# The first input chunk of a convolution taken token tile by token tile, and its tiles turned and scaled by one product

## The chip, the cores and the metric

The kernel runs on one core of a Trainium2 chip. The metric is the device time of one launch in microseconds. Before the change it was 2068.19 us, the median of three runs (2065.84 to 2072.87). The profiled execution took 2066.58 us, of which the trace covers 2064.8 us.

The engines are TensorE (PE in the rows; its weight loads are PEld), VectorE (DVE), ScalarE (ACT), GpSimd (POOL) and SyncE (SP, which only issues transfers here). Each takes its own instructions strictly in the order written, and the engines meet only through semaphores. All the matrix work below is float32.

## The reference

A trunk of two layers over 1024 tokens of 1024 features: layer 0 mixes tokens by stick-breaking attention, layer 1 by a causal convolution module, and each is followed by a mixture of experts (MoE). The change lies where layer 0's MoE ends and layer 1's convolution module begins:

```python
        x = x + g2[:, None, :] * moe_ffn(h, ...)            # end of layer 0
        h = modulate(rms_norm(x, norm1_g[layer]), sh1, sc1) # start of layer 1

def rms_norm(x, g):
    y = xf * lax.rsqrt(jnp.mean(xf * xf, axis=-1, keepdims=True) + NORM_EPS)
    return (y * g.astype(jnp.float32)).astype(x.dtype)

def conformer_conv_module(h, w_in, b_in, w_dw, b_dw, ln_g, ln_b, w_out, b_out):
    u = h @ w_in + b_in
    u = u[..., :D] * jax.nn.sigmoid(u[..., D:])
    u = lax.conv_general_dilated(u, w_dw, ..., padding=[(CONV_WIDTH - 1, 0)], feature_group_count=D) + b_dw
    u = jax.nn.silu(layer_norm(u, ln_g, ln_b))
    return u @ w_out + b_out
```

The convolution has 31 taps and works on each feature by itself.

## The kernel before

**Tiles.** The 1024 tokens are 8 tiles of 128; `xtile(t)` holds tile t with its tokens on the 128 partitions. The 1024 features are 8 chunks of 128. The convolution wants features on the partitions and tokens along the row, so the normalised rows have to be turned. The turned rows, 8 chunks by 1024 tokens, are `hT`. The convolution stage goes through the tokens in two halves, h = 0 with the first five tiles (640 tokens, `FIRST` = 5) and h = 1 with the last three (384 tokens).

**Lead-in, one tile after another.** `combine(0, t)` (VectorE, L1309 and L1311) adds a tile's two gathered expert rows to x. ScalarE squares and sums the tile (L660) and takes the root (L666). `norm_scale(2, t)` (VectorE) takes the reciprocal of the root (L988) and multiplies the tile by it into one of four buffers `hbuf` (L999, 128x1024). `turn(2, t)` (TensorE, L1471) turns the eight 128x128 blocks of that buffer into a pair of banks of the accumulator memory `ps`; a pair holds one tile, and `turn_bank` says which. `norm_keep(2, t)` reads the turned tile out, with the layer's scale and shift, into `hT`: chunks 0 to 3 on ScalarE (L673), chunks 4 to 7 on VectorE (L1005). VectorE's loop over t is `combine(0, t)`, `norm_scale(2, t-1)`, `norm_keep(2, t-2)`, in this order. ScalarE's is square and root of t, then `norm_keep(2, t-2)`.

**Input products.** `gated_input(i, part)` (TensorE, L1720) makes chunk i of h @ w_in for one half of the tokens: part 0 is the gates, part 1 the values, i = 0 to 7 the chunks for h = 0 and i = 8 to 15 those for h = 1. One part at h = 0 is 16 products with 320 tokens in each. `gate(i)` (ScalarE, L832) takes the sigmoid of the gates; `gated(i)` (VectorE, L1338) multiplies it with the values into `u_all`. There are three pairs of banks for the parts of successive chunks, so that product i (from i = 2 on) waits for `gated(i - 2)`.

**Convolution.** VectorE takes 11 of the 16 chunk halves, with 31 instructions to each (L1374 for the first tap, L1376 for the others). The instructions `gated(1)` to `gated(15)` are put between them at places fixed in a table, `GATED_AT`; `gated(0)` stands ahead of all of them. TensorE takes the other five halves (`sum_taps`, L1757) and turns finished chunks back (`turn_chunk`, L1739), in places fixed by two more tables. What follows is layer norm (L1347 its statistics on VectorE), the projection (`project_out`, L1792) and layer 1's MoE.

**Order around the change.** TensorE: tiles 0 to 4 turned; `turned(2, 4)`, a wait until tile 4 is in `hT`; gates of chunk 0; tiles 5 and 6 turned; values of chunk 0; tile 7 turned; a wait until it is in `hT`; then chunk after chunk. ScalarE has `gate(0)` behind `norm_keep(2, 4)`. VectorE ends the lead-in with `norm_keep(2, 6)` and `norm_keep(2, 7)`, then clears a border and folds a small table (L1330, L1331), and then takes `gated(0)` and the first tap. The weights of the input products come from SyncE's queue into the three slots of `ring`; from the fourth load on, a slot is refilled when a product counter is reached. GpSimd's queue builds tables for `sum_taps` after the fold.

## Time and profile before

| | |
|---|---|
| median of three runs | 2068.19 us |
| the profiled execution | 2066.58 us, span 2064.8 us |
| PE busy | 1904.0 us, 92% of the span |
| DVE busy | 1182.1 us, 57% |
| ACT busy | 483.3 us, 23% |
| POOL busy | 303.1 us, 15% |
| lead-in, first combine to the first convolution tap | 1162.98 to 1219.23 us |
| convolution taps on DVE | 1219.23 to 1521.56 us |

The busy shares are averages over stages with quite different limits. For this change the trace is read in three stretches: the lead-in, the convolution and what comes behind the last tap. In each the question is which engine never stands idle.

### The profile page before, as it was taken

The numbers are of one execution on the slowest core, as the hardware profiler recorded it, in microseconds if no ns is written. First come the engines' busy times: TensorE is split into PE (matmuls) and PEld (weight loads), VectorE is DVE, ScalarE is ACT, GpSimd is POOL, SyncE is SP. The second block draws the span as 40 slices with busy tenths as digits, with TensorE's granted clock in tenths as the row PEclk, the third lists the DMA queues.
The fourth block names the chain that finished last, engine by engine and source line by source line (L and its number), as shares of the span: only waits on it lengthen the run. The fifth ranks groups of instructions, "written<-read, shape, count | busy, mean of one in ns | idle before, by whom it ended". The sixth has DMA issues, their size and how long they took to land.

```text
span 2064.8 us, 49936 instructions
## 1 busy us (share of the span) xinstructions
PE 1904.0 (92%) x19736; PEld 1182.4 (57%) x19736; DVE 1182.1 (57%) x2101; ACT 483.3 (23%) x1017; POOL 303.1 (15%) x464
## 2 busy tenths in 40 slices
PE   6999999999999959999999489999899699999990
PEld 3444444445666636777777367655444477777770
DVE  4548500478899953333333569999995433333336
ACT  3110100456777730000000230000535000000002
POOL 0001120000000012222222400000001122222223
PEclk9999999799999979999999689999999799999995
DMA  9557520100530089768985703043106899954456
GB/s 395 222 204 290 199 62 0 42 11 24 199 125 6 16 337 369 258 253 295 370 333 206 292 1 108 2 122 107 52 0 243 306 408 407 336 202 173 174 174 259
DMA packets 122780, 391.43 MB, mean 190 GB/s; under 512 B 23841, under 2 KB 44961, under 8 KB 118433
## 3 DMA queue, kind: packets, MB, share of 16 engines
q1 hardware_dynamic: 72720, 303.48, 38.7%
q0 software_dynamic: 21904, 66.99, 9.0%
q10 hardware_dynamic: 28032, 19.17, 3.1%
q8 instruction: 95, 1.56, 0.3%
q14 instruction: 29, 0.23, 0.0%
HBM read 337.33 MB, written 47.49 MB: 186 GB/s over the span
## 4 chain that ended last, share of the span: by engine, by line
PE 85%; DVE 8%; DMA 4%; ACT 1%; issue 1%; SPq 0%; POOL 0%; ACTq 0%; DVEq 0%; POOLq 0%
PE ps L1668 24%; PE ps L1678 12%; PE ps L1720 10%; PE ps L1494 9%; PE ps L1605 5%; PE ps L1549 5%; PE ps L1563 4%; PE ps L1576 4%; PE ps L1588 4%; DVE kv L1376 3%; PE ps L1792 3%; DMA kv<-in_w_ada 2%; PE ps L1757 1%; DVE pbuf L1060 1%; DMA kv<-in_w_gate_up 1%
## 5 line engine op out<-in xcount | busy, mean ns | idle before, releaser
L1668 PE MATMUL ps<-kv,hT 128*32 128x256 f32 x5504 | 386.8, 379 | 1.3 <-DMA kv<-in_w_gate_up 1.3
L1668 PEld LDWEIGHTS ps<-kv,hT 128*32 128x32 f32 x5504 | 240.9, 110 | 63.3 <-issue 1.9
L1376 DVE SCALAR_TENSOR_TENSOR kv<-kv,cols 128x640 f32<-128x640 f32 (+1 forms) x330 | 266.2, 807 | 11.2
L1249 DVE TENSOR_TENSOR hT<-hT,modc 128x256 f32<-128x256 f32 x146 | 62.1, 425 | 332.7 <-PE ps L1668 332.6
L1720 PE MATMUL ps<-hT,ring 128*128 128x320 f32 (+1 forms) x768 | 225.9, 455 | 6.3 <-ACT hT L673 6.3
L1494 PE MATMUL ps<-hT,ring 128*128 128x512 f32 x512 | 223.3, 597 | 1.2 <-DVE hT L1040 1.2
L788 ACT ACTIVATE hT<-ps 128x128 f32<-128x128 f32 x146 | 40.5, 277 | 741.6 <-PE ps L1668 741.6
L1073 DVE TENSOR_TENSOR_SCAN pbuf<-hT 128x128 f32<-128x128 f32 (+7 forms) x128 | 173.1, 1353 | 47.0 <-ACT hT L730 46.7
L1720 PEld LDWEIGHTS ps<-hT,ring 128*128 128x128 f32 x768 | 146.5, 192 | 82.3 <-ACT hT L673 6.9
L1494 PEld LDWEIGHTS ps<-hT,ring 128*128 128x128 f32 x512 | 97.2, 191 | 125.2 <-issue 123.3
L1668 PE MATMUL ps<-ring,hT 128*32 128x256 f32 x2560 | 151.0, 387 | 13.0 <-DVE hT L1249 11.4
L587 POOL DMA_INDIRECT hT<-h_rows,idx_now x150 | 146.1, 974 | 112.6 <-POOL idx_now L599 109.9
L1668 PE MATMUL ps<-hT 128*32 128x256 f32 x1280 | 146.0, 379 | 0.0
L1261 DVE TENSOR_TENSOR hT<-ps,bcC 128x256 f32<-128x256 f32 x146 | 61.9, 424 | 124.6 <-PE ps L1678 124.6
L1668 PEld LDWEIGHTS ps<-ring,hT 128*32 128x32 f32 x2560 | 101.5, 112 | 54.3 <-issue 15.9
L1678 PE MATMUL ps<-kv,hT 128*32 128x256 f32 x2112 | 127.8, 379 | 1.5 <-DVE hT L1257 1.5
L599 POOL COPY idx_now<-slot_tok 128x1 int32 x146 | 48.2, 330 | 449.7 <-DVE hT L1243 449.6
L1668 PEld LDWEIGHTS ps<-hT 128*32 128x32 f32 x1280 | 92.3, 110 | 37.3
L1792 PE MATMUL ps<-ring,hT 128*128 128x512 f32 x256 | 112.5, 593 | 0.0
L1549 PE MATMUL ps<-ring,hT 128*128 128x512 f32 x256 | 110.0, 592 | 0.0
L1060 DVE SCALAR_TENSOR_TENSOR pbuf<-kv,cond,pbuf 128x512 f32<-128x512 f32 x140 | 105.3, 752 | 5.0
L730 ACT ACTIVATE hT<-ps 128x128 f32<-128x128 f32 (+7 forms) x128 | 84.6, 661 | 94.7 <-PE ps L1566 88.8
(254 smaller groups left out, 2387.5 us busy)
## 6 DMA issues: line engine op xcount, KB each, us to landing
kv<-in_w_gate_up SPq DMA_DIRECT2D x136, 512.0 KB
kv<-in_w_ada SPq DMA_DIRECT2D x20, 2048.0 KB, 7.8
ring<-in_w_gate_up SPq DMA_DIRECT2D x80, 512.0 KB
kv<-in_w_down SPq DMA_DIRECT2D x48, 512.0 KB
ring<-in_w_down SPq DMA_DIRECT2D x40, 512.0 KB
hT<-in_w_gate_up SPq DMA_DIRECT2D x40, 512.0 KB
expert_rows<-hT ACTq DMA_DIRECT2D x584, 32.0 KB
ring<-in_w_in SPq DMA_DIRECT2D x32, 512.0 KB, 12.1
```

The costliest lines, as they stand in the source:

```text
L587: pool.indirect_dma_start(out=xg[u], out_offset=None, in_=h_dram[l].rearrange("t (q d) -> (t q) d", q=QUARTERS), in_offset=bass.IndirectOf ...
L730: nc.scalar.activation(omega[:, u, 0:w], z_of(p, u)[:, 0:w], ACT.Sigmoid, scale=-HD ** -0.5).then_inc(omega_done, 1)
L1060: ins = V.scalar_tensor_tensor(ada_sum[k], vslot[u][:, 512 * c:512 * c + 512], cond[:, c:c + 1], ada_sum[k] if c else bias[:, u, :], ALU.m ...
L1073: V.tensor_tensor_scan(pbuf[:, u, D - w:D][:, ::-1], omega[:, u, 0:w][:, ::-1], omega[:, u, 0:w], 1.0, ALU.mult, ALU.bypass).then_inc(scan ...
L1376: ins = V.scalar_tensor_tensor(new, old, w_dw_c[:, c, k:k + 1], new, ALU.mult, ALU.add)
L1494: ins = mm(bank(qk_bank(cc) + half), ring[:, j % 3, D * q + P * c:D * q + P * c + P], hT[:, c, 512 * half:512 * half + 512], start=(c == 0 ...
L1549: ins = mm(bank(qk_bank(t) + half), hT[:, c, t * P:(t + 1) * P], ring[:, (4 + half) % 3, 512 * c:512 * c + 512], start=(c == 0), stop=(c = ...
L1605: ins = mm(wo_bank(qb, half), oTs[qb % 2][:, c, :], ring[:, half, 512 * c:512 * c + 512], start=(c == 0), stop=(c == DC - 1))
L1668: ins = mm(bank(0)[UNIT * q:UNIT * (q + 1), 0:2 * P], xT[:, c, :], wset[s][q // 2][:, 512 * c + 256 * (q % 2):512 * c + 256 * (q % 2) + 25 ...
L1678: ins = mm(bank(6)[UNIT * q:UNIT * (q + 1), 0:QUARTER], haT[:, UNIT * f:UNIT * (f + 1)], wdown[s][f][:, QUARTER * q:QUARTER * (q + 1)], st ...
L1720: ins = mm(bank((gates_bank, values_bank)[part](i) + b)[:, 0:w], ring[:, j % 3, 512 * k + P * (c % 4):512 * k + P * (c % 4) + P], hT[:, k, ...
L1792: ins = mm(out_bank(t, half), hT[:, c, t * P:(t + 1) * P], ring[:, (8 + half) % 3, 512 * c:512 * c + 512], start=(c == 0), stop=(c == DC - 1))
```

## The change

1. `norm_scale(2, t)` no longer multiplies the tile (128x1024). It multiplies the unit matrix by the tile's reciprocal roots (128x128), so that `hbuf` holds a diagonal matrix in its first 128 columns.
2. `turn(2, t)` no longer turns a scaled copy. It multiplies each 128x128 block of the unscaled `xtile(t)`, as weights, with that diagonal, and so turns and scales at once. These are eight ordinary products to a tile in place of eight transposes.
3. Chunk 0 at h = 0 is made tile by tile: `first_input(t, part)` takes eight products with the 128 tokens of tile t as soon as the tile is in `hT`. In a pair of banks three tiles lie in the first bank and two in the second, so `gate(0)` and `gated(0)` become two instructions each, of 384 and 256 tokens.
4. TensorE's order: each tile's gates part, the next tile's turn, the tile's values part, for tiles 0 to 4; then the gates of chunk 1, tile 6, the values of chunk 1, tile 7, and the wait for tile 7.
5. ScalarE takes `gate(0)` one step of its loop later, after the last tile's root and `norm_keep(2, 5)`.

```diff
-            return ... else 0 if t == TT - 1 else 2 * (t % 2)
+            return ... else 0 if t >= FIRST else 2 * (t % 2)
...
+        def first_column(t):
+            return P * t if t < 3 else 512 + P * (t - 3)
+
+        FIRST_PARTS = ((0, 3), (3, FIRST))
...
+                if i == 0:
+                    for t0, t1 in FIRST_PARTS:
+                        at = 512 * gates_bank(0) + first_column(t0)
+                        ins = nc.scalar.activation(usig[:, 0, P * t0:P * t1], ps[:, at:at + P * (t1 - t0)], ACT.Sigmoid,
+                                                   bias=b_in_c[:, 8:9])
+                    ins.then_inc(usig_done, 1)
+                    return
...
-                if t == FIRST + 1:
+                if t == FIRST + 2:
                     gate(0)
...
+                if n == 2:
+                    V.tensor_scalar(hbuf[t % 4][:, 0:P], ident[:, :], rstd[:, t:t + 1], None, ALU.mult).then_inc(h_made, 1)
+                    return
                 V.tensor_scalar(hrow(n, t), xtile(t), rstd[:, t:t + 1], None, ALU.mult).then_inc(h_made, 1)
...
-                    ins = nc.tensor.transpose(bank(turn_bank(n, t), 2)[:, c * P:(c + 1) * P],
-                                              hrow(n, t)[:, c * P:(c + 1) * P], ident[:, :])
+                    to = bank(turn_bank(n, t), 2)[:, c * P:(c + 1) * P]
+                    if n == 2:
+                        ins = mm(to, xtile(t)[:, c * P:(c + 1) * P], hbuf[t % 4][:, 0:P], start=True, stop=True,
+                                 skip_group_check=True)
+                    else:
+                        ins = nc.tensor.transpose(to, hrow(n, t)[:, c * P:(c + 1) * P], ident[:, :])
...
-            for t in range(FIRST):
-                turn(2, t)
-            turned(2, FIRST - 1)
+            def first_input(t, part):
+                pe.wait_ge(cv_loaded[part], 16 * PARTS)
+                turned(2, t)
+                to = ps[:, 512 * (gates_bank, values_bank)[part](0):][:, first_column(t):first_column(t) + P]
+                for k in range(DC):
+                    ins = mm(to, ring[:, part, 512 * k:512 * k + P], hT[:, k, t * P:(t + 1) * P],
+                             start=(k == 0), stop=(k == DC - 1), skip_group_check=True)
+                if t == FIRST - 1:
+                    ins.then_inc((gates_done, values_done)[part], 1)
...
-            gated_input(0, 0)
-            turn(2, FIRST)
+            turn(2, 0)
+            for t in range(FIRST):
+                first_input(t, 0)
+                turn(2, t + 1)
+                first_input(t, 1)
+            gated_input(1, 0)
             turn(2, FIRST + 1)
-            gated_input(0, 1)
-            turn(2, FIRST + 2)
-            turned(2, TT - 1)
             for i in range(1, 2 * DC):
                 if i >= 2:
                     pe.wait_ge(u_done, i - 1)
-                gated_input(i, 0)
+                    gated_input(i, 0)
                 pe.wait_ge(usig_done, i)
                 gated_input(i, 1)
+                if i == 1:
+                    turn(2, TT - 1)
+                    turned(2, TT - 1)
```

TensorE's program before, from the turn of tile 0 to the first chunk turned back (L1471 turns a tile, L1720 is an input product, L1739 turns a chunk back):

```order
L1471 MATMUL ps<-ident,pbuf 128x128 x16
L1471 MATMUL ps<-ident,bcA 128x128 x8
L1471 MATMUL ps<-ident,bcB 128x128 x8
L1471 MATMUL ps<-ident,pbuf 128x128 x8
L1720 MATMUL ps<-hT,ring 128x320 x16
L1471 MATMUL ps<-ident,pbuf 128x128 x8
L1471 MATMUL ps<-ident,bcA 128x128 x8
L1720 MATMUL ps<-hT,ring 128x320 x16
L1471 MATMUL ps<-ident,bcB 128x128 x8
L1720 MATMUL ps<-hT,ring 128x320 x64
L1739 MATMUL ps<-ident,kv 128x128 x5
```

The same program now, from the values of tile 2 (with the gates of tile 3 behind them) to the first chunk turned back (L1495 turns a tile, L1739 is the new product of one tile, L1753 is `gated_input`, L1772 turns a chunk back):

```order
L1739 MATMUL ps<-hT,ring 128x128 x16
L1495 MATMUL ps<-pbuf,xq 128x128 x8
L1739 MATMUL ps<-hT,ring 128x128 x16
L1495 MATMUL ps<-pbuf,xq 128x128 x8
L1739 MATMUL ps<-hT,ring 128x128 x8
L1753 MATMUL ps<-hT,ring 128x320 x16
L1495 MATMUL ps<-bcA,xq 128x128 x8
L1753 MATMUL ps<-hT,ring 128x320 x16
L1495 MATMUL ps<-bcB,xq 128x128 x8
L1753 MATMUL ps<-hT,ring 128x320 x32
L1772 MATMUL ps<-ident,kv 128x128 x5
```

The products of chunk 0 are spread between the turns; the turn of tile 7 (the row with bcB) had 32 products of 320 tokens ahead of it and now has 32 of 320 and 80 of 128.

VectorE's program before, from the last lead-in step that still follows a combine to the convolution (L988 and L999 are `norm_scale`, L1005 `norm_keep`, L1338 `gated(0)`):

```order
L1005 TENSOR_SCALAR hT<-ps,modc 128x128 x4
L988 RECIPROCAL rstd<-rstd 128x1
L999 TENSOR_SCALAR bcB<-xq,rstd 128x1024
L1005 TENSOR_SCALAR hT<-ps,modc 128x128 x8
L1330 MEMSET kv 128x8x30
L1331 TENSOR_REDUCE maskb<-ident 128x32
L1338 SCALAR_TENSOR_TENSOR kv<-ps,cols,kv 128x640
L1374 TENSOR_SCALAR kv<-kv,cols 128x640
```

The same place of VectorE's program now:

```order
L1020 TENSOR_SCALAR hT<-ps,modc 128x128 x4
L1000 RECIPROCAL rstd<-rstd 128x1
L1012 TENSOR_SCALAR bcB<-ident,rstd 128x128
L1020 TENSOR_SCALAR hT<-ps,modc 128x128 x8
L1345 MEMSET kv 128x8x30
L1346 TENSOR_REDUCE maskb<-ident 128x32
L1356 SCALAR_TENSOR_TENSOR kv<-ps,cols,kv 128x384
L1356 SCALAR_TENSOR_TENSOR kv<-ps,cols,kv 128x256
L1396 TENSOR_SCALAR kv<-kv,cols 128x640
```

Nothing moves on VectorE: `norm_keep` of tiles 6 and 7 still stands ahead of `gated(0)` and of the first tap.

## Rows read from the trace of the kernel before

**Rows 1.** The page, part 1: busy us, share of the span, instructions.

```profile
PE 1904.0 (92%) x19736; PEld 1182.4 (57%) x19736; DVE 1182.1 (57%) x2101; ACT 483.3 (23%) x1017; POOL 303.1 (15%) x464
```

**Rows 2.** Chain of waits, convolution and behind: start us, us, what.

```profile
1218.17 34.72 PE ps L1720 x128
...
1521.02 0.63 DVE kv L1376
1522.24 13.73 PE ps L1792 x32
```

**Rows 3.** DVE in 1219 to 1441.8 us, groups: busy us, mean ns | idle before.

```profile
L1376 DVE SCALAR_TENSOR_TENSOR kv<-kv,cols 128x640 f32<-128x640 f32 (+1 forms) x224 | 200.6, 895 | 7.5
```

**Rows 4.** Waits of DVE, 1219 to 1522 us: us in total, times, longest.

```profile
DVE bn_part L1347 <- ACT kv L848: 0.2, 1, 0.2
```

**Rows 5.** Timeline of PE behind the last tap: start us, us, instructions [idle before].

```profile
1521.70 0.55 PE L1739 MATMUL ps<-ident,kv 128*128 128x128 f32 x3 [1.59 <-DVE kv L1376]
```

**Rows 6.** Timeline, end of the lead-in, PE and DVE.

```profile
1193.69 11.65 PE L1720 MATMUL ps<-hT,ring 128*128 128x320 f32 x32 [4.71 <-ACT hT L673]
...
1205.18 1.04 PE L1471 MATMUL ps<-ident,pbuf 128*128 128x128 f32 x8
...
1206.92 8.78 PE L1720 MATMUL ps<-hT,ring 128*128 128x320 f32 x32
...
1215.54 1.04 PE L1471 MATMUL ps<-ident,bcB 128*128 128x128 f32 x8
...
1216.62 1.37 DVE L1005 TENSOR_SCALAR hT<-ps,modc 128x128 f32<-128x128 f32 x4 [5.54 <-PE ps L1471]
...
1218.33 0.87 DVE L1338 SCALAR_TENSOR_TENSOR kv<-ps,cols,kv 128x640 f32<-128x640 f32 x1
...
1219.23 1.57 DVE L1374 TENSOR_SCALAR kv<-kv,cols 128x640 f32<-128x640 f32 x1
```

**Rows 7.** Timeline of the lead-in, tiles 0 to 4, all engines.

```profile
1168.87 0.75 DVE L999 TENSOR_SCALAR pbuf<-xq,rstd 128x1024 f32<-128x1024 f32 x1
...
1169.68 1.97 PE L1471 MATMUL ps<-ident,pbuf 128*128 128x128 f32 x8 [17.29 <-DVE pbuf L999]
...
1172.17 1.06 ACT L660 ACTIVATE oT<-xq 128x1024 f32<-128x1024 f32 x1 [1.90 <-DVE xq L1311]
...
1173.56 1.48 ACT L673 ACTIVATE hT<-ps,modc 128x128 f32<-128x128 f32 x4
1174.19 1.27 DVE L1309 SCALAR_TENSOR_TENSOR xq<-kv,wts,xq 128x1024 f32<-128x1024 f32 x1
...
1176.70 0.15 DVE L988 RECIPROCAL rstd<-rstd 128x1 f32<-128x1 f32 x1
...
1178.84 1.27 DVE L1309 SCALAR_TENSOR_TENSOR xq<-kv,wts,xq 128x1024 f32<-128x1024 f32 x1
```

**Rows 8.** Weight loads (PEld) of float32 products, 128x128, timeline.

```profile
32.11 1.86 PEld L1462 LDWEIGHTS ps<-ones,kv 128*128 128x128 f32 x16 [0.84 <-issue]
...
757.35 0.55 PEld L1642 LDWEIGHTS ps<-kv,upper 128*128 128x128 f32 x2
757.79 0.54 PEld L1643 LDWEIGHTS ps<-kv,ones 128*128 128x128 f32 x2
```

**Rows 9.** DVE, one instruction of 128x128 between buffers: ns min/median/max.

```profile
L1319 DVE CAST lane<-iota_i x1: 215/215/215, 743.7 to 743.7; 128x128 f32<-128x128 int32 x1
```

**Rows 10.** Stretches: us, busy of PE, PEld, DVE, ACT, POOL; granted clock, DMA.

```profile
1185.00:1190.00 5.00, 1.97 (x8) 1.57 (x8) 4.93 (x9) 2.83 (x7) 0.00 (x0) 0.50 0.03 11
...
1194.00:1199.00 5.00, 5.00 (x10) 3.22 (x10) 2.17 (x4) 0.94 (x1) 0.00 (x0) 0.50 0.00 0
1199.00:1204.00 5.00, 5.00 (x19) 3.47 (x18) 0.00 (x0) 0.00 (x0) 0.00 (x0) 0.97 0.01 3
...
775.00:779.00 4.00, 3.92 (x40) 2.12 (x44) 0.87 (x2) 0.00 (x0) 2.14 (x3) 0.50 0.95 305
779.00:781.00 2.00, 1.89 (x32) 0.87 (x24) 0.05 (x1) 0.05 (x1) 0.00 (x0) 0.88 0.98 346
```

More of the change, by code:

```diff
@@ L270, in turn_bank @@
                 return 4 * (t % 2)
-            return (2, 4, 2, 4, 2, 0, 2, 0)[t] if n == 3 else (0, 2, 0, 2, 4, 2, 4, 2)[t] if n == 0 else 0 if t == TT - 1 else 2 * (t % 2)
+            return (2, 4, 2, 4, 2, 0, 2, 0)[t] if n == 3 else (0, 2, 0, 2, 4, 2, 4, 2)[t] if n == 0 else 0 if t >= FIRST else 2 * (t % 2)
         def logits_bank(l, half):
@@ L1337, in gated @@
                 at = CW - 1 + WIDTH[0] * h
+                if i == 0:
+                    for t0, t1 in FIRST_PARTS:
+                        src = 512 * values_bank(0) + first_column(t0)
+                        ins = V.scalar_tensor_tensor(u_all[:, 0, at + P * t0:at + P * t1], ps[:, src:src + P * (t1 - t0)],
+                                                     b_in_c[:, 0:1], usig[:, 0, P * t0:P * t1], ALU.add, ALU.mult)
+                    ins.then_inc(u_done, 1)
+                    return
                 V.scalar_tensor_tensor(in_parts(h, u_all[:, c, at:at + WIDTH[h]]), parts(h, values_bank(i)),
```

## The prediction, on record before the changed kernel ran

> **What bounds the kernel now.** I read the page's busy shares first: PE is busy 92% of the span and DVE 57% [rows 1]. Such a share says nothing about one stage, so I went on to the chain of waits. At the convolution it names PE's input products, and near the end DVE's taps, then PE's projection [rows 2]. A chain follows one engine at a time, so I asked the groups of DVE in the convolution. Within 222.8 us (1219 to 1441.8) DVE's taps stood idle 7.5 us in 224 steps, which is the small gap between neighbouring instructions [rows 3]. The only wait that DVE has for another engine from the first tap to the last is 0.2 us [rows 4]. PE on its side waits 1.59 us for the last tap [rows 5], and its projection follows at once [rows 2]. So both engines are full, but DVE is the one that never waits: what starts its taps later ends the kernel later by the same amount, and what lets PE run ahead is given back at the next wait for DVE.
>
> So the price of the change is one number: when DVE starts the first tap. Now it is 1219.23. The end of the lead-in shows what holds it there [rows 6]: tile 7's turn at 1215.54, `norm_keep` at 1216.62, `gated(0)` at 1218.33, the tap. PE's order sets it: from 1193.69 to 1216.6 PE hardly pauses. Before 1193.69 DVE sets the pace: one combine begins at 1174.19, the next at 1178.84, 4.65 us to a tile, and PE turns for 1.97 us of them [rows 7].
>
> **The change part by part.**
>
> *DVE's share.* The 128x1024 multiplication of 0.75 us [rows 7] becomes 128x128. No row shows that multiplication at this size; a copy of it took 0.215 us [rows 9], the reciprocal of one column 0.15 us [rows 7]. I take 0.2, the nearest row. That frees about 0.55 us in each tile, 4.4 us in all, if DVE still sets the pace. It doesn't, as the next sum shows, so I cost it at nothing beyond the first tile, whose turn comes 0.55 us earlier, at 1169.1.
>
> *A turn.* A transpose is one record in the trace, a float32 product two: `gated_input` issues 16 products to a part and shows 32 records, a turn issues 8 transposes and shows 8 [rows 6]. Records of 320 tokens follow each other every 0.27 us at full clock (8.78 / 32), 0.84 ns to a token, so 128 tokens take 0.108 us. The weight load must keep up: 16 loads of 128x128 from 32.11 us on take 1.86 us with the last one's tail, 0.11 us each [rows 8]. So a step is 0.11 us, a turn or a tile's part (16 records) 1.76 us at full clock, 3.5 us at half. A turn was 0.87 us at full clock: tiles 5 and 6 are both turned between 1205.18 and 1206.92 [rows 6]. Eight turns cost 7 us more.
>
> *Do load and product overlap?* The trace has no long series of 128-token products with new 128x128 weights. The nearest rows are two pairs at half clock, whose loads begin 757.35 and 757.79, 0.22 us to a load [rows 8]: twice 0.11, so load and product lie beside each other there. The bounds are 0.108 (product alone) and 0.22 us (load and product in turn) at full clock; I take 0.11, as these rows do, and make the upper side a rival.
> The Trainium skill speaks against the change here: "TensorE: Matmul & The Clock Gate", section "Back-to-back issue gap", says that in a stream of loads and products both together set the spacing, for 128 columns some 81 ns against 56 ns for the product alone. By this ratio a step would be an estimated 0.16 us and the kernel some 22 us slower; no row here shows it at full clock, and the half-clock rows disagree.
>
> *Chunk 0 by tile.* 32 + 32 records of 0.27 us were 17.2 us, and 10 parts of 1.76 us are 17.6: nothing gained in work. It gains by starting early. But the same work now stands ahead of tile 7, and so do both parts of chunk 1, 2 x 8.6 us, which stood behind it.
>
> *PE's new order, summed.* The turn of tile 0 starts at 1169.1, at half clock: granted 0.50 throughout the lead-in [rows 10], that is 1.2 GHz. 3.5 us: 1172.6. The gates of tile 0 wait for `norm_keep`. ScalarE has a square and root ahead of it, 1.4 us (1172.17 to 1173.56) from the end of tile 2's combine, which DVE begins at 1169.2 and which takes 2.5 us (1174.19 to 1176.70), and needs 1.48 [rows 7]: 1171.8 + 1.4 + 1.5, and PE goes on at 1174.8. From there it hardly waits: one tile's 3 x 1.76 = 5.3 us cover DVE's combine, reciprocal, diagonal and `norm_keep` (4.65 - 0.55 = 4.1 us). To tile 7's turn stand 10 parts and 7 turns, 17 x 1.76 = 29.9 us, and chunk 1, 17.2: 47.1 us, to 1221.9 at full clock. To this come the clock and small waits.
>
> *The clock.* Twice the trace shows PE going over to unbroken work at a granted 0.50. From 1193.69 PE works without a gap, and 1194 to 1199 is still at 0.50, the next stretch at 0.97; in the MoE 775 to 779 is at 0.50 and 779 to 781 at 0.88 [rows 10]. So 4.5 to 5.3 us of such work went at half speed, and half of that is lost: 2.2 to 2.7 us here. At the least nothing is lost (the first turn, 16 records without a gap, brings the clock up already). At the most the clock stays low until tile 2 or 3, as each tile waits for the last: 8 us. I take 2.3, and 0.2 us for waits at semaphores: tile 7's turn ends at 1224.4.
>
> *DVE again.* From the end of that turn, 1215.54 + 1.04 = 1216.6, to the first tap it took 2.65 us [rows 6]. `gated(0)` in two pieces adds one fixed cost, 0.2 us. The tap starts at 1224.4 + 2.85 = 1227.25, and 1227.25 - 1219.23 is **8.0 us later**.
>
> *What is hidden.* ScalarE loads its function table once and not three times here, and takes `gate(0)` at about 1206 when chunk 0 is done: PE asks for it only at the values of chunk 1, some 8 us later. PE's third chunk waits for `gated(0)`, 1227.3, where before it began at 1235.5, the middle of 34.72 us from 1218.17 [rows 2]: PE is 8 us ahead there and DVE 8 us behind. PE gives the lead back at the first chunk turned back. DVE ends that chunk 31 taps and one `gated` after its first tap, 32 x 0.93 us (208.1 / 224 [rows 3]): about 1249 before and 1257 now. PE came to it at 1252.9 and would now at 1244.6, so it waits some 12 us. From there it trails by some 4 us, less than DVE, so that no `gated` finds its product missing. GpSimd's tables wait for the fold, 8 us later, and are asked for past 1300. SyncE's refills hang on product counters, and so on PE's own progress; none is asked for earlier.
>
> *The sum.* The profiled execution took 2066.58 us, 1.6 below the median; 2066.6 + 8.0 = 2074.6 us, against the median **2076.2 us**.
>
> **The rivals.**
>
> *The clock comes up with the first turn.* Then 1221.9 + 0.2 + 2.85 = 1224.95, or 5.7 us later: 2073.9. For it: the turn of tile 0 is a product now and runs 3.5 us without a gap. Against: in the lead-in before, transposes in 1.97 of 5 us left it at 0.50 [rows 10], and behind this turn PE stands 2.2 us. The difference from no change could not be told; measurements of this kernel tell 0.3%, 6.2 us, from none.
>
> *Load and product overlap in part only.* There are 18 units of 16 records, 288 steps. Halfway between the bounds a step is 0.165 us: 288 x 0.055 = 16 us more, 24 us later, 2092; with no overlap at all 288 x 0.11 = 32 us more, 2108. For it: no row shows this form in a long series. Against it: the half-clock pairs [rows 8].
>
> *PE sets the convolution's end.* Then what counts is when PE begins the third chunk: 1227.3 in place of 1235.4, and the kernel is 8 us **faster**, 2060. For it: the chain names PE's products for the stage's beginning [rows 2]. It decides if DVE has 8 us of idle time somewhere between its first tap and its last; the waits show 0.2 us [rows 4], so I give it little.
>
> **How the numbers follow.** The forecast has 0.52, with its own range of 6.3 to 11 us later (2074.5 to 2079). The clock with the first turn has 0.27 (within 0.3%). Partial overlap, or a clock that stays low for several tiles, has 0.12 (slower). PE at the end has 0.09 (faster). So slower 0.64, same 0.27, faster 0.09. The range leaves out the faster case and the partial overlap. It goes from 2070, the early clock less half of the 7 us over which the three runs lie, to 2086, the clock low for several tiles (8 us lost in place of 2.3) and the same half.
>
> **What would show it.** In the profile after, the first tap near 1227 and the last near 1529.6, with DVE idle some 18 us behind `norm_keep` of tile 5, waiting for PE's turns of tiles 6 and 7; a turn at 1.76 us with 16 records; the clock full by about 1180; PE waiting some 12 us for the first finished chunk at about 1245. The prediction is wrong if the last tap comes no later than 1521.6, if the records of a turn follow each other at more than 0.12 us at full clock, or if something behind the last tap moves by other than the shift of that tap.

## The result, and the profile after

| | before | after |
|---|---|---|
| median of 16 runs each, us | 2068.31 | 2075.71 |
| ratio of the runs, 95% interval | | 1.0033 [1.0026, 1.0041] |
| profiled execution, us | 2066.58 | 2073.01 |
| its span, us | 2064.8 | 2071.2 |
| first tap of the convolution begins, us | 1219.23 | 1227.67 |
| PE's record behind the last tap begins, us | 1521.70 | 1528.84 |

The change makes the kernel about 7 us slower. The profiled execution is 6.43 us longer, and its difference is laid out by three moments: the first tap comes 8.44 us later, the last tap 7.14 us later, the end 6.4 us later.

The page of after, part 1, against [rows 1]. PE has 6 us more work in all, DVE 3 us less.

```profile
PE 1910.1 (92%) x19896; PEld 1195.4 (58%) x19896; DVE 1179.0 (57%) x2102; ACT 482.3 (23%) x1016; POOL 301.2 (15%) x464
```

Timeline of after, lead-in, against [rows 7] and [rows 6]: start us, us, instructions, in brackets the idle time ahead of them and what ended it. L1012 is the diagonal, L1495 a turn, L1739 a tile's part of chunk 0, L1753 a part of a later chunk.

```profile
1169.01 0.28 DVE L1012 TENSOR_SCALAR pbuf<-ident,rstd 128x128 f32<-128x128 f32 x1
...
1169.35 3.78 PE L1495 MATMUL ps<-pbuf,xq 128*128 128x128 f32 x16 [17.19 <-DVE pbuf L1012]
...
1174.82 3.75 PE L1739 MATMUL ps<-hT,ring 128*128 128x128 f32 x16 [1.69 <-ACT hT L678]
1178.37 2.13 PE L1495 MATMUL ps<-pbuf,xq 128*128 128x128 f32 x16
1180.33 3.83 PE L1739 MATMUL ps<-hT,ring 128*128 128x128 f32 x32
1184.00 1.95 PE L1495 MATMUL ps<-bcA,xq 128*128 128x128 f32 x16
...
1189.46 1.95 PE L1495 MATMUL ps<-bcB,xq 128*128 128x128 f32 x16
...
1214.34 8.78 PE L1753 MATMUL ps<-hT,ring 128*128 128x320 f32 x32
...
1222.95 1.95 PE L1495 MATMUL ps<-bcB,xq 128*128 128x128 f32 x16
...
1224.94 1.36 DVE L1020 TENSOR_SCALAR hT<-ps,modc 128x128 f32<-128x128 f32 x4 [9.04 <-PE ps L1495]
...
1226.65 0.99 DVE L1356 SCALAR_TENSOR_TENSOR kv<-ps,cols,kv 128x384 f32<-128x384 f32 x2
1227.67 1.45 DVE L1396 TENSOR_SCALAR kv<-kv,cols 128x640 f32<-128x640 f32 x1
```

A turn has 16 records now and takes 1.95 us at full clock, its last record's tail with it. From 1184.00 to 1189.46 PE does one tile without a gap: two parts and a turn, 48 records in 5.46 us, 0.114 us each. Tile 7's turn stands behind chunk 1 and ends 8.3 us later than before; DVE waits for it, and the first tap waits for DVE.

The granted clock of after (the column behind POOL's, 1.00 is 2.4 GHz and 0.50 is 1.2 GHz; against [rows 10]):

```profile
1170.00:1175.00 5.00, 3.31 (x16) 3.05 (x16) 3.96 (x9) 3.22 (x9) 4.07 (x4) 0.50 1.00 368
1175.00:1180.00 5.00, 5.00 (x30) 5.00 (x30) 2.37 (x4) 1.45 (x3) 2.48 (x4) 0.63 0.91 322
1180.00:1185.00 5.00, 5.00 (x46) 4.98 (x45) 4.20 (x8) 2.06 (x5) 0.10 (x1) 1.00 0.80 287
```

The first turn ran at 0.50 and did not bring the clock up; the first part, at 3.75 us, still ran at 0.50; full speed came during the second turn.

In the convolution, first DVE's waits for other engines (1206 to 1530 us: us in total, times, longest), then DVE's taps from 1227.6 to 1450.4 (busy, mean ns, idle), then PE's waits for DVE's finished chunks, from the timeline:

```profile
DVE hT L1020 <- PE ps L1495: 19.5, 2, 10.4
```

```profile
L1398 DVE SCALAR_TENSOR_TENSOR kv<-kv,cols 128x640 f32<-128x640 f32 (+1 forms) x224 | 199.5, 891 | 7.5
```

```profile
1257.59 1.33 PE L1772 MATMUL ps<-ident,kv 128*128 128x128 f32 x5 [12.35 <-DVE kv L1398]
1258.71 35.59 PE L1753 MATMUL ps<-hT,ring 128*128 128x320 f32 x128
1294.14 0.71 PE L1772 MATMUL ps<-ident,kv 128*128 128x128 f32 x5
...
1528.84 0.55 PE L1772 MATMUL ps<-ident,kv 128*128 128x128 f32 x3 [1.80 <-DVE kv L1398]
```

All of DVE's 19.5 us lie ahead of the first tap; between the first and the last it waits for nobody. The same 224 taps that took 200.6 us [rows 3] take 199.5. PE, the busier engine, gives its lead back at 1257.59 by standing idle, and waits again for the last tap as it did in [rows 5].

### The profile page after: what moved, and what is told of

Read it like the earlier page. It is cut to its first block, busy times and chain, and to the rows that moved or that the text cites. A ratio compares the mean times of both kernels' runs of the same rounds, so it can differ in the third digit from the quotient of the medians.

```text
span 2071.2 us, 50265 instructions
## 1 busy us (share of the span) xinstructions
PE 1910.1 (92%) x19896; PEld 1195.4 (58%) x19896; DVE 1179.0 (57%) x2102; ACT 482.3 (23%) x1016; POOL 301.2 (15%) x464
## 3 DMA queue, kind: packets, MB, share of 16 engines
q8 instruction: 96, 1.57, 0.3%
## 4 chain that ended last, share of the span: by engine, by line
PE 75%; DVE 18%; DMA 4%; issue 2%; ACT 1%; SPq 0%; POOL 0%; ACTq 0%; DVEq 0%; POOLq 0%
PE ps L1694 24%; DVE kv L1398 13%; PE ps L1704 12%; PE ps L1520 9%; PE ps L1631 5%; PE ps L1575 5%; PE ps L1589 4%; PE ps L1602 4%; PE ps L1614 4%; PE ps L1825 3%; PE ps L1739 1%; DVE pbuf L1075 1%; DMA kv<-in_w_gate_up 1%; PE ps L1753 1%; PE ps L1592 1%
## 5 line engine op out<-in xcount | busy, mean ns | idle before, releaser
L1753 PE MATMUL ps<-hT,ring 128*128 128x320 f32 (+1 forms) x704 | 206.7, 454 | 2.9 <-DVE kv L1356 2.9
L1753 PEld LDWEIGHTS ps<-hT,ring 128*128 128x128 f32 x704 | 133.4, 191 | 72.5 <-issue 5.4
L1520 PEld LDWEIGHTS ps<-hT,ring 128*128 128x128 f32 x512 | 97.2, 191 | 125.2 <-issue 123.6
L1694 PE MATMUL ps<-ring,hT 128*32 128x256 f32 x2560 | 151.1, 388 | 12.8 <-DVE hT L1264 11.2
```

The lines of the kernel that those rows point to most:

```text
L1520: ins = mm(bank(qk_bank(cc) + half), ring[:, j % 3, D * q + P * c:D * q + P * c + P], hT[:, c, 512 * half:512 * half + 512], start=(c == 0 ...
L1694: ins = mm(bank(0)[UNIT * q:UNIT * (q + 1), 0:2 * P], xT[:, c, :], wset[s][q // 2][:, 512 * c + 256 * (q % 2):512 * c + 256 * (q % 2) + 25 ...
L1753: ins = mm(bank((gates_bank, values_bank)[part](i) + b)[:, 0:w], ring[:, j % 3, 512 * k + P * (c % 4):512 * k + P * (c % 4) + P], hT[:, k, ...
```

## The experiments

The first four ask what sets the end, the next three what each part of the change costs, the last three how far the order can be mended. A time "behind the combine" counts from the start of the first combine of that trace (1162.98 us before, 1162.85 after), as the executions differ by a microsecond or two ahead of it.

**e6: DVE 8 us late, in the kernel before.** Eleven multiplications of 128x1024 ahead of `gated(0)`, written to a buffer that is free there.

```diff
+            for _ in range(11):
+                step(V.tensor_scalar(bcA[:, :], xtile(0), 1.0, None, ALU.mult))
             gated(0)
```

> The kernel before with some 8 us of idle work on VectorE (11 multiplications of 128x1024 by one, 0.75 us each) ahead of gated(0); nothing else is changed. Theory: the first tap comes 8 us later and the kernel with it: about 2076 us, ratio 1.004, as the changed kernel. Rival (TensorE's products): TensorE's third chunk would wait for gated(0) only until 1227, and it comes to it at 1235.5, so no change, ratio 1.000.

Measured: 1.0046 [1.0032, 1.006], 2080.02 us against 2068.62 of before beside it. The eleven instructions took 9.55 us, and the first tap came 65.9 us behind the combine, 9.6 later than before. PE's wait for the last tap, against [rows 5]:

```profile
1531.25 0.91 PE L1741 MATMUL ps<-ident,kv 128*128 128x128 f32 x3 [2.51 <-DVE kv L1378]
```

This record comes 367.1 us behind the combine, 8.4 later than before: the last tap follows the first one, less some 1 us, mostly because the first tap itself is shorter here (0.61 us for 1.57). By the ratio the kernel is 9.5 us longer (6.6 to 12.4). The profiled execution became 12.8 us longer from the combine to its end, so 4.4 of these arose behind the last tap: 1.6 up to the end of the 32 projection products, where the granted clock was 0.66 from 1530 to 1535 us, 1.0 in PE's wait for the MoE's first weights (2.3 us for 1.3); the rest is not traced.

**e7: PE 8 us more work, in the kernel after.** Fifteen products of 320 tokens behind chunk 2, where PE is going to be ahead of DVE.

```diff
+                if i == 2:
+                    for k in range(15):
+                        mm(bank(0)[:, 0:320], ident[:, :], hT[:, k % DC, 0:320], start=True, stop=True)
```

> The changed kernel with 15 more products of 320 tokens (30 records, 8.1 us) on TensorE behind chunk 2, where it waits 12.35 us for the first finished chunk of taps; their result is not used. Theory: they are hidden in that wait, no change against the changed kernel, ratio 1.003 (1.0025 to 1.0045). Rival (TensorE's products set the end): 8 us on top of the changed kernel, ratio 1.007.

Measured: 1.0034 [1.0022, 1.0046], the ratio of after itself. The timeline of e7 shows where the work went:

```profile
1256.33 1.33 PE L1772 MATMUL ps<-ident,kv 128*128 128x128 f32 x5 [4.27 <-DVE kv L1398]
```

PE's wait for the first finished chunk fell from 12.35 to 4.27 us, by the 8 us that were put in. DVE again waits for nobody behind its first tap, and PE's record behind the last tap comes 366.2 us behind the combine, in after 366.0. So at this place an 8 us delay of DVE costs time, and one of PE costs nothing that the runs can tell (the interval reaches 2.5 us to either side): the late first tap is the cause. Behind the last tap the profiled execution of e7 took 3.7 us more than that of after, which lies 2.7 us under its own median, while e7's lies at its median; the ratios show no such difference.

**e1: all tiles ahead of chunk 1, in the kernel after.**

```diff
-            gated_input(1, 0)
             turn(2, FIRST + 1)
+            turn(2, TT - 1)
+            turned(2, TT - 1)
             for i in range(1, 2 * DC):
                 if i >= 2:
                     pe.wait_ge(u_done, i - 1)
-                    gated_input(i, 0)
+                gated_input(i, 0)
                 pe.wait_ge(usig_done, i)
                 gated_input(i, 1)
-                if i == 1:
-                    turn(2, TT - 1)
-                    turned(2, TT - 1)
```

> The changed kernel with one edit: TensorE turns tiles 6 and 7 straight after chunk 0, ahead of both parts of chunk 1. Theory (VectorE's first tap sets the end): the last turn ends near 1209 in place of 1224.9, the first tap starts near 1212 in place of 1227.7, 15 to 16 us earlier; against the kernel before (1219.2) 7 to 8 us earlier, so about 2060 us, ratio 0.996. Rival (TensorE's input products set the end): TensorE has the same work and begins the third chunk near 1227.7 as now, so the time stays at the changed kernel's, ratio 1.003.

Measured: 0.9958 [0.9945, 0.9971]. Its timeline at the end of the lead-in:

```profile
1209.02 2.02 PE L1495 MATMUL ps<-bcB,xq 128*128 128x128 f32 x16 [1.64 <-ACT hT L678]
...
1212.64 27.72 PE L1753 MATMUL ps<-hT,ring 128*128 128x320 f32 x102 [1.60 <-ACT hT L678]
...
1213.83 1.45 DVE L1396 TENSOR_SCALAR kv<-kv,cols 128x640 f32<-128x640 f32 x1
```

The first tap begins 50.4 us behind the combine, against 64.8 in after and 56.3 before. With chunk 1 behind tiles 6 and 7, the change makes the kernel faster than before. The first tap gained 14.4 us on after and the median 15.3, so the place of chunk 1, ahead of these two turns, is the whole of the loss and more.

**e4: only DVE's copies of tiles 6 and 7 moved, in the kernel after.** DVE's parts of `norm_keep` of tiles 6 and 7 go between taps, so the first tap waits for neither turn; PE's order stays.

```diff
+KEPT_AT = {(0, 9): 6, (0, 19): 7}
...
-                if t >= 2:
+                if 2 <= t < TT:
                     norm_keep(2, t - 2)
...
+                    if (d, k) in KEPT_AT:
+                        norm_keep(2, KEPT_AT[d, k])
```

> The changed kernel with TensorE's program untouched; VectorE no longer ends the lead-in with norm_keep of tiles 6 and 7 but takes them between taps 9 and 19 of the first chunk, and gated(0) right after the last reciprocal root. Theory: the first tap starts near 1207, less 2.6 us for the two norm_keep among the taps: 17 to 18 us earlier than in the changed kernel, about 10 us earlier than before, about 2058 us, ratio 0.995. Rival (TensorE's products): nothing changes for TensorE but a third chunk that begins 1 to 2 us earlier, ratio 1.002 to 1.003.

Measured: 0.9967 [0.9956, 0.9978], 2061.73 us: the sign as expected, the size short by 3.5 us or so. Its waits of DVE show most of it:

```profile
DVE kv L1357 <- ACT kv L841: 1.6, 1, 1.6
DVE bn_part L1370 <- ACT kv L861: 1.1, 1, 1.1
DVE kv L1361 <- PE ps L1756: 0.8, 2, 0.7
DVE bn_part L1370 <- ACT ring L861: 0.5, 1, 0.5
```

Once the taps start early, DVE is no longer the engine that never waits: it waits 1.6 us for ScalarE's first gate, then for PE's products, and at the layer norm for PE's tap sums as ScalarE copies them. The first tap came 44.0 us behind the combine, 12.2 earlier than before, but PE's record behind the last tap only 8.5 earlier: 2.6 us are the two copies, which now stand between taps, 2.4 the waits behind the first of these lines, and 1.0 came back as the first tap took 0.61 us. Another 1.2 us were lost right behind the last tap, where the 32 projection products took 15.09 us in place of 13.90 after PE had waited 2.64 us. The first tap's moment sets the end only as long as PE keeps ahead.

**e3: the diagonal alone, in the kernel before.** Its turns become products; everything else stays.

```diff
+                if n == 2:
+                    V.tensor_scalar(hbuf[t % 4][:, 0:P], ident[:, :], rstd[:, t:t + 1], None, ALU.mult).then_inc(h_made, 1)
+                    return
...
+                    if n == 2:
+                        ins = mm(to, xtile(t)[:, c * P:(c + 1) * P], hbuf[t % 4][:, 0:P], start=True, stop=True, ...)
...
```

> The kernel before with only the diagonal: VectorE multiplies the unit matrix, TensorE turns and scales by products; chunk 0 stays whole and in its old place. Theory: VectorE's tile takes 4.1 in place of 4.65 us, so the gates of chunk 0 start about 3 us earlier; tiles 5 to 7 cost 0.9 us more each. If the clock comes up no earlier: first tap +1.5 us, ratio 1.0007; if the turns (3.5 of 4.1 us busy) bring the clock up in the lead-in: first tap 1 to 2 us earlier, ratio 0.9993. Rival (the doubled records are the loss): +7 us, ratio 1.003.

Measured: 1.0007 [0.9998, 1.0017]. Chunk 0's gates and tile 7's turn in its timeline:

```profile
1192.35 11.86 PE L1727 MATMUL ps<-hT,ring 128*128 128x320 f32 x32 [4.64 <-ACT hT L673]
...
1216.24 1.95 PE L1476 MATMUL ps<-bcB,xq 128*128 128x128 f32 x16
```

Tile 7's turn starts 0.7 us later than before and takes 0.91 us more [rows 6], which is the 1.6 us by which the first tap moved (1220.84). In the old order the turns of tiles 0 to 4 lie beside DVE's combines, whose shorter `norm_scale` even lets the gates start 1.3 us earlier than [rows 6] (1192.35 and 1193.69), where some 3 were expected; the gates are 0.2 us longer, and the turns of tiles 5, 6 and 7 add 2.7. That makes the 1.6. Of the two cases of the expectation neither fits as it stands: the turns, products now, did bring the clock up within the lead-in (granted 1.00 from 1176 to 1180 and from 1186 to 1190 us, 0.50 from 1182 to 1184), but PE then waited 4.64 us and the gates began at 0.50 (1192 to 1198). What the clock gave there was lost again before it could move the first tap, and the time is that of the case in which it comes up no earlier.

**e2: the new order alone.** After, with the scaled copy and the transposes of before.

```diff
-                if n == 2:
-                    V.tensor_scalar(hbuf[t % 4][:, 0:P], ident[:, :], rstd[:, t:t + 1], None, ALU.mult).then_inc(h_made, 1)
-                    return
...
-                    if n == 2:
-                        ins = mm(to, xtile(t)[:, c * P:(c + 1) * P], hbuf[t % 4][:, 0:P], start=True, stop=True, ...)
-                    else:
-                        ins = nc.tensor.transpose(to, hrow(n, t)[:, c * P:(c + 1) * P], ident[:, :])
+                    ins = nc.tensor.transpose(to, hrow(n, t)[:, c * P:(c + 1) * P], ident[:, :])
```

> The changed kernel with the diagonal undone: VectorE scales the whole tile (128x1024) and TensorE turns it with eight transposes, 8 records in place of 16; chunk 0 by tile and the new order stay. Theory: VectorE paces the lead-in again (4.65 us a tile), tile 7's turn ends 1 to 4 us earlier (1221 to 1223.5), the first tap and the kernel likewise: 2071 to 2074 us, ratio 1.0015 to 1.003. So at most half of the loss is the products', the rest the order's. Rival (the doubled records are the loss): eight turns cost 0.9 us less each, 7 us, and the kernel is back at ratio 1.000.

Measured: 1.0014 [1.0003, 1.0024]. The last turn and the first tap in its timeline:

```profile
1219.19 1.04 PE L1491 MATMUL ps<-ident,bcB 128*128 128x128 f32 x8
...
1223.00 1.45 DVE L1393 TENSOR_SCALAR kv<-kv,cols 128x640 f32<-128x640 f32 x1
```

The first tap comes 60.0 us behind the combine: 3.7 us are the order's, and the other 4.8 us of after's 64.8 come with the products. The products cost 4.8 us in the new order and 1.6 in the old, as in after PE waits for nobody between tiles from 1174.82 on. That is more than half of the loss, by the ratios too (1.0033 to 1.0014), where at most half was expected: the last turn ends 4.7 us earlier than in after and not 1 to 4.

**e8: PE kept busy ahead of tile 0, in the kernel after.** Seventy small products ahead of `turn(2, 0)`.

```diff
+            for _ in range(70):
+                mm(bank(4)[:, 0:P], ident[:, :], ones[:, :], start=True, stop=True)
             turn(2, 0)
```

> The changed kernel with 70 idle products (128x128, 140 records, about 15 us) on TensorE between the end of the mixture of experts and the turn of tile 0, where it waits 17 us; their result is not used. Theory: the clock is at 2.4 GHz when tile 0 is turned, so of the half-speed work up to 1179 about 2 us are saved (the first turn's saving is lost to ScalarE's norm_keep of tile 0): first tap 2 us earlier, ratio 1.0023. If the clock cost more than the sum says: 4 us or more, ratio 1.0015. If the extra products end after 1169, the kernel is later by that.

Measured: 1.003 [1.0018, 1.0042], not to be told from after. The timeline and the granted clock of e8:

```profile
1167.67 2.05 PE L1495 MATMUL ps<-pbuf,xq 128*128 128x128 f32 x16 [1.40 <-DVE pbuf L1012]
1173.13 2.92 PE L1739 MATMUL ps<-hT,ring 128*128 128x128 f32 x16 [3.41 <-ACT hT L678]
1175.84 2.73 PE L1495 MATMUL ps<-pbuf,xq 128*128 128x128 f32 x16
```

```profile
1165.00:1170.00 5.00, 3.33 (x28) 2.94 (x26) 4.89 (x6) 2.23 (x6) 3.78 (x5) 1.00 1.01 385
1170.00:1175.00 5.00, 1.87 (x13) 1.90 (x14) 4.60 (x11) 3.49 (x8) 3.61 (x4) 0.91 0.98 364
1175.00:1180.00 5.00, 5.00 (x36) 5.00 (x36) 1.39 (x5) 2.19 (x7) 2.06 (x3) 0.75 0.97 378
```

The clock was full at tile 0's turn, which took 2.05 us in place of 3.78, but PE then waited 3.41 us for ScalarE and not 1.69, so the turn's gain went into that wait. Behind the wait the clock fell, and the next turn took 2.73 us. The first tap came 64.0 us behind the combine, 0.8 earlier than in after, where I had expected 2. Even this 0.8 can't be put down to the idle products: e7, whose lead-in is that of after, has its first tap at 64.0 too, as its clock came up a little sooner in the first part (3.36 us for 3.75). The lead-in is held by ScalarE's reading of tile 0 there, and in this run the clock that was brought up ahead of that wait was lost behind it.

**e5: e1 with the transposes of before.** Both edits, e1's and e2's.

> Chunk 0 by tile, but with the scaled tile and transposes of before, and tiles 6 and 7 turned ahead of chunk 1. Theory: the last turn ends at 1206 to 1209, the first tap starts at 1209 to 1212, 7 to 10 us earlier than before: 2058 to 2061 us, ratio 0.995 to 0.9965, at or 2 us under the version with products and the same order. Rival (TensorE's products set the end): TensorE begins the third chunk near 1225 to 1228 as in the changed kernel, ratio 1.002 to 1.003.

Measured: 0.996 [0.9947, 0.9974], as e1. The first tap came 46.0 us behind the combine, 4.4 earlier than e1's, and only 1.9 of it were left at the last tap, as DVE now waited 1.5 us in all for products and 1.1 for ScalarE's copy of a tap sum.

e5, e1 and after differ by one part each, so the first tap's 8.6 us of delay behind the combine can be laid out by part: chunk 0 by tile, with transposes and all tiles first, brings it 10.2 us ahead of before (e5), the products put it back by 4.4 (e1), and chunk 1 ahead of tiles 6 and 7 by 14.4 (after).

**e9 and e10: other banks for tiles 6 and 7, with products (e1) and with transposes (e5).** In e1 and e5 tiles 5, 6 and 7 share one pair of banks, so each turn waits until the tile before has been read.

```diff
-            return ... else 0 if t >= FIRST else 2 * (t % 2)
+            return ... else (0, 2, 0, 2, 0, 0, 2, 0)[t]
...
             turn(2, TT - 1)
-            turned(2, TT - 1)
+            turned(2, TT - 2)
             for i in range(1, 2 * DC):
...
                 gated_input(i, 1)
+                if i == 1:
+                    turned(2, TT - 1)
```

> The kernel after with all eight tiles turned ahead of the second input chunk, as in e1, and with the turns of tiles 5, 6 and 7 going to banks 0, 2 and 0 instead of all three to bank 0, so that tile 7's turn no longer waits until ScalarE has read tile 6 out of the same bank, and PE goes on to the second chunk when tile 6 has been read, without waiting for tile 7's reading. In e1's trace PE waits 1.64 us ahead of tile 7's turn and 1.60 us ahead of the second chunk. Theory (the first tap sets the end until PE becomes the limit): both waits go, the turn of tile 7 comes 1.6 us earlier, the first tap about 1.7 us earlier against the first combine than e1's 50.4 us, so 48.7 us; PE begins its third stretch about 3.3 us earlier, so DVE's waits for PE in the convolution (4.2 us in 2 steps with e1) fall or stay. Last tap 1.5 to 3 us ahead of e1's, ratio 0.9945 to 0.9952 against before. Rival: the start of the convolution is no longer what counts at this size, because DVE's waits for PE's products later in the convolution grow by what the first tap gains: ratio as e1, 0.9958, with DVE's waits 1.7 us longer.

> The same two edits to e5, the kernel that has the order of e1 but turns the tiles ahead of the convolution by transposes of the scaled tile, as before. In e5's trace PE waits 2.60 us for ScalarE's reading of tile 6, which stands behind the function table and the gate of chunk 0, and 1.60 us ahead of the second chunk. Theory: tile 7's turn comes some 2.5 us earlier, DVE's part of tile 7 directly behind its part of tile 6, the first tap about 2.3 us earlier than e5's 46.0 us behind the first combine, so 43.7 us, and PE's third stretch about 2.7 us earlier; e5 had DVE waiting for PE for some 2.6 us, which should not grow, since PE gains as much. Ratio 0.9943 to 0.995 against before. Against e9 this tells what the products with the diagonal cost once neither order nor banks hold PE: by the theory about 0.0005 to 0.001 more time in e9 (7 us of products, mostly hidden by DVE's combines until tile 5). Rival: PE's own products set the end now, so e10 ends as early as e9 plus the 5 us that PE saves on the turns, 0.992.

Measured: e9 0.9944 [0.9931, 0.9957], e10 0.9943 [0.993, 0.9957]; medians 2056.94 and 2056.59 us against 2067.85 of before beside them. Both are faster than before and after. The timeline of e9, then its only wait of DVE from 1206 to 1520 us:

```profile
1205.21 1.95 PE L1495 MATMUL ps<-bcB,xq 128*128 128x128 f32 x16
...
1207.06 28.26 PE L1753 MATMUL ps<-hT,ring 128*128 128x320 f32 x104
...
1209.94 1.45 DVE L1396 TENSOR_SCALAR kv<-kv,cols 128x640 f32<-128x640 f32 x1
```

```profile
DVE hT L1020 <- PE ps L1495: 0.4, 1, 0.4
```

Both waits of e1's PE are gone, the first tap comes 47.3 us behind the combine (48.7 expected), and DVE waits for nothing in the convolution; the last tap gained 4.2 us on e1's, more than the 1.5 to 3 expected. Of these, 3.2 are the first tap's; 0.8 are shorter taps (272.3 us in all for 273.2), and 0.2 the one wait that e1's DVE had in the convolution.

In e10 the first tap came 42.9 us behind the combine (43.7 expected), 4.3 ahead of e9's, and its last tap was still 3.5 us ahead. Yet the two kernels take the same time by their medians and ratios; a difference of 0.0005 to 0.001, as expected, is less than these intervals can tell. Behind the last tap e10's profiled execution took 5.6 us more. Part of it shows in the granted clock at PE's wait for that tap, e10 first, then e9:

```profile
1505.00:1515.00 10.00, 8.09 (x18) 3.52 (x18) 9.56 (x16) 2.87 (x5) 0.00 (x0) 0.83 0.00 0
```

```profile
1505.00:1515.00 10.00, 8.22 (x22) 3.62 (x21) 9.52 (x16) 2.58 (x4) 0.00 (x0) 1.00 0.00 0
```

and part at the MoE's first weights, for which PE waits 4.6 us in e10 and 1.3 in e9: these waits of PE (1505 to 2060 us, e10 first):

```profile
PE ps L1687 <- DMA kv<-in_w_gate_up: 4.6, 1, 4.6
```

```profile
PE ps L1694 <- DMA kv<-in_w_gate_up: 1.3, 1, 1.3
```

The clock took 1.7 us (32 projection products in 15.60 us where e9 needs 13.90 for them), the weights 3.3. Whether every execution of e10 loses this, and why the weights come no earlier, these runs leave open.

## Why the prediction was right

*What bounds the kernel.* The whole forecast rested on DVE's taps setting the end. The result bears it out from both sides: e6 moves DVE alone and the last tap follows, e7 moves PE alone and it does not. The rival of PE setting the convolution's end is refuted by e7 and by after itself, where PE stood 12.35 us idle (12 forecast) and the kernel became slower.

*The sum up to the first tap.* The diagonal took 0.28 us where 0.2 was taken. PE went on at 1174.82 (1174.8 forecast). In a series a record took 0.114 us (0.11), which makes 0.9 us over the 240 records of the five tiles. The clock cost 1.9 us, 1.8 in the first part (3.55 us at half speed) and the rest in the turn behind it, against 2.3 taken. The 0.2 us for waits at semaphores are not found, and the tail of the last turn adds 0.2. Tile 7's turn ended at 1224.9 (1224.4), and 2.8 us lay from there to the tap (2.85). The sum of these small errors is 0.4: the first tap came 8.44 us later, 8.0 were forecast.

*Load and product.* 48 records in 5.46 us, 0.114 us each where the product alone takes 0.108, show that a 128x128 weight load and a product of 128 tokens lie beside each other almost fully at full clock. The rival of a partial overlap falls. The Trainium skill's section "Back-to-back issue gap" (page "TensorE: Matmul & The Clock Gate"), weighed in the prediction, doesn't hold for this stream: by its 81 ns against 56 a step would have been an estimated 0.16 us, and it was 0.114.

*The clock with the first turn.* This rival, the nearest one, falls by two rows: the clock stood at 0.50 through the first turn and the first part. In e8, where the first turn did run at full clock, at most 0.8 us came of it and not the 2.3 that I gave this rival: ScalarE's reading of tile 0 comes next, and the clock fell again behind that wait.

*What was hidden.* PE was forecast to trail by 4 us behind its long wait and trailed by 6.4 (1294.14 in after; 1287.73 before). Of the missing 2.4 us, 0.9 are the wait, which ended 4.9 us behind the place where before began this record (1257.59 and 1252.73), and 1.6 the clock, which the sum left out: behind the wait it was low. The granted clock of after around the wait:

```profile
1250.00:1255.00 5.00, 0.00 (x0) 0.00 (x0) 4.79 (x7) 0.00 (x0) 0.00 (x0) 0.54 0.00 0
1255.00:1260.00 5.00, 2.41 (x8) 2.02 (x9) 4.82 (x7) 0.70 (x1) 0.00 (x0) 0.50 0.00 0
1260.00:1265.00 5.00, 5.00 (x18) 3.50 (x18) 4.86 (x6) 0.00 (x0) 0.00 (x0) 0.93 0.01 3
```

The five records of the turn-back took 1.33 us and not 0.71, the 128 products behind it 35.59 where before they took 34.62. It cost nothing in the end, as 6.4 is still less than DVE's delay.

*Behind the first tap.* I carried the 8 us through to the end unchanged, and that is the term that was off: 7.14 were left at the last tap, 6.4 at the end. Of the 1.3 us between first and last tap, 1.1 are the shorter taps (200.6 and 199.5 us), 0.2 the wait of [rows 4], which is gone. Most of the 0.7 us behind the last tap comes at the very end, in a wait of before's DVE for an output transfer that after does not have:

```profile
2047.05 1.28 DVE L992 SCALAR_TENSOR_TENSOR pbuf<-xq,rstd,bcA 128x1024 f32<-128x1024 f32 x1 [0.58 <-DMA out_x<-pbuf]
```

So something behind the last tap did move by other than the shift of that tap, which the prediction names as a sign of being wrong; it is small, and no part of the mechanism. The forecast for the profiled execution, 2074.6, was thereby 1.6 us too long, and the median of after, 2075.71, is 0.5 under the 2076.2 of the prediction. That the median fits better is luck: after's profiled execution lies 2.7 us under its median, before's 1.7, and the prediction took before's distance for after too.

## What to carry to other kernels

Find the engine that never waits in a stage and ask of every reordering when that engine's first instruction of the stage starts; work that is put ahead of the last thing which that engine waits for is paid nearly in full, even if it fills idle time of the busiest engine. Here the two parts of chunk 1, 17.2 us of work ahead of the last tile's turn, moved the first tap by 14.4 us and turned a gain of 0.4% (e1) into a loss of 0.3%. And look which buffers the moved work shares: two waits for one pair of banks were worth another 4 us at the last tap.

## What the runs showed of the hardware

Taps that run while GpSimd has a 128x1024 operation are longer. In before, 16 taps beside one, DVE's row first:

```profile
1402.36 16.22 DVE L1376 SCALAR_TENSOR_TENSOR kv<-kv,cols 128x640 f32<-128x640 f32 x16
```

```profile
1403.45 2.47 POOL L627 TENSOR_TENSOR oT<-maskb,iota_i 128x1024 f32<-128x1024 f32 x1 [13.91 <-PE ps L1757]
```

In after the same 16 taps met it at their start, behind `gated`:

```profile
1410.62 15.69 DVE L1398 SCALAR_TENSOR_TENSOR kv<-kv,cols 128x640 f32<-128x640 f32 x16
```

```profile
1409.86 1.96 POOL L632 TENSOR_TENSOR oT<-maskb,iota_i 128x1024 f32<-128x1024 f32 x1 [13.91 <-PE ps L1790]
```

That is 0.53 us less, and the next 12 taps give 0.47 less (12.53 and 12.06), which makes up nearly all of the 1.1 us. The first tap shows it best: it took 1.57 us before [rows 6] and 1.45 in after, each beside such an operation, and 0.61 in e6, where GpSimd's operation ended 8 us ahead of it:

```profile
1219.67 2.22 POOL L627 TENSOR_TENSOR oT<-maskb,iota_i 128x1024 f32<-128x1024 f32 x1 [37.85 <-DVE maskb L1331]
...
1229.96 0.61 DVE L1376 TENSOR_SCALAR kv<-kv,cols 128x640 f32<-128x640 f32 x1
```

The operation beside after's first tap:

```profile
1226.86 1.91 POOL L632 TENSOR_TENSOR oT<-maskb,iota_i 128x1024 f32<-128x1024 f32 x1 [46.76 <-DVE maskb L1346]
```

It ends at 1228.77, and the tap, which began at 1227.67, at 1229.12. The Trainium skill ("SBUF — State Buffer", section "SBUF: two separate sides") says that VectorE and GpSimd share one pair of ports to that memory as a lock: a VectorE operation that works in a two-port mode, or that reads two inputs there while GpSimd reads too, and a GpSimd operation exclude each other, and the later one stands still until the other is done. No run shows in which mode the first tap works. If it needs the lock, it would end 0.61 us behind GpSimd's operation, at an estimated 1229.38; the trace has 1229.12, so it agrees to 0.3 us. In before the same reckoning gives 1221.06 and the trace 1220.80. In e4, where GpSimd's operation ended at 1207.84 and the first tap began at 1208.46, the tap took 0.61 us, as in e6. No kernel here moved GpSimd's operation alone: that the one lengthens the other is read from these coincidences and not from an edit of its own.

The second is what PE's granted clock did around its waits (a value between 0.50 and 1.00 is a stretch that had both levels). In the wait of 12.35 us in after it went to 0.50, and in e8 one of 3.41 us was followed by a stretch at 0.75. The wait for the last tap can be compared across kernels, as the same 32 projection products follow it: behind 1.80 us in after and 1.78 in e9 they took 13.90 us, behind 1.91 in e10 15.60, behind 2.51 in e6 15.21 and behind 2.64 in e4 15.09. These are single executions, and no rule is drawn from them; but a wait of 2 us for another engine cost up to 1.7 us more behind it, which no sum here had.
